# Transformer block on eight cores: up units cast in the back projection, moved reciprocals and low parts, products of ones in seven waits of TensorE

### Which function is being tuned?

```python
def reference(x, mem, ...):
    h = rmsnorm(x, norm_mix_pre)
    y = hybrid_mixer(h, w_in, ...)            # stick-breaking attention, RG-LRU, spatial gating, then @ w_out
    x = x + rmsnorm(y, norm_mix_post)
    h = rmsnorm(x, norm_xa_pre)
    y = memory_cross_attention(h, rmsnorm(mem, norm_mem), w_q, w_kv, w_o)
    x = x + rmsnorm(y, norm_xa_post)
    h = rmsnorm(x, norm_ffn_pre)
    y = conv_gated_ffn(h, w_up, conv_w, conv_b, w_down)
    return x + rmsnorm(y, norm_ffn_post)
```

### What was edited?

1. `idle_products` multiplies the 128 x 128 tile of ones by itself, into a PSUM bank whose content is not used. It stands at these waits: before and after the first unit's wait of the own projections (10, 6 and 4 products), at the end of that stage (5), in the fourth slot of `attention` (5), at the end of `attention` (3), and, at both joins, 9 products ahead of the first weight units and 2 more behind each of the first four tiles.
2. In the back projection (`out`) the high and low parts of up units 0 and 1 are made in the last two rounds; the results go to four PSUM banks in turn instead of two; three quarters of the third out unit's products come ahead of the last quarter of the first two.
3. In the softmax tail VectorE makes the low parts of the probabilities ahead of the peaks of the last head, and the low parts of the sums ahead of the unit's low part; ScalarE reads the sums ahead of the table load.
4. Four of the first chunk's eight low parts move from the end of the own projections to the start of `attention`; the last chunk's decay, bracket and root move out of the slots of chunk 7 into slots behind them; one reciprocal and one unit's low part take other places; the wait for the last memory values moves behind the second out unit.

```diff
+def idle_products(nc, C, bank, n):
+    for _ in range(n):
+        nc.tensor.matmul(bank[:, 0:P], C["ones"][:, :], C["ones"][:, :], start=True, stop=True)
...
                 value(0)
-                for k in range(KD):
+                for k in range(KD // 2):
                     dve.wait_ge(n1_hi, k + 1)
...
+                pe.wait_ge(made, 2)
+                idle_products(nc, C, PS[:, 7], 10)
+                pe.wait_ge(x_in[0], 16)
+                idle_products(nc, C, PS[:, 7], 6)
                 first = W.unit(pe, P)
+                idle_products(nc, C, PS[:, 7], 4)
                 for k in range(2):
...
                 part(7)
+                idle_products(nc, C, PS[:, 2], 5)
...
         N = ChunkNorm(nc, S, C, B)
-        h_hi, h_lo, h_used = sem("h_hi"), sem("h_lo"), sem("h_used")
+        h_hi, h_lo, h_used, first_lo = sem("h_hi"), sem("h_lo"), sem("h_used"), sem("first_lo")
         own_head_in, headed = sem("own_head_in"), sem("headed")
...
         CONVOLVED = [(c + 1, s) for c in range(NC - 2) for s in (1, 2)] + [(NC - 2, 7), (NC - 2, 8), (NC - 1, 3), (NC - 1, 4)]
-        DECAYED = [(c + 1, 6) for c in range(NC - 2)] + [(NC - 1, 2), (NC - 1, 7)]
-        ROOTED = [(c + 1, 7) for c in range(NC - 2)] + [(NC - 1, 3), (NC - 1, 8)]
-        SWEPT = [(c + 2, 1) for c in range(NC - 3)] + [(NC - 2, 8), (NC - 1, 4), (NC, 1)]
+        DECAYED = [(c + 1, 6) for c in range(NC - 2)] + [(NC - 1, 2), (NC, 0)]
+        ROOTED = [(c + 1, 7) for c in range(NC - 2)] + [(NC - 1, 3), (NC, 1)]
+        SWEPT = [(c + 2, 1) for c in range(NC - 3)] + [(NC - 2, 8), (NC - 1, 4), (NC, 2)]
...
                             sp.wait_ge(h_lo, KD * (c - 2))
+                        else:
+                            sp.wait_ge(first_lo, KD // 2)
                         N.load(sp, A, c, c - 2)
...
                         nc.scalar.activation(leave[0:n, g % 2, 0:q, 0:CH], z, ACT.Sigmoid, scale=-SCALE).then_inc(left_out, 1)
-                    if chunk_at(DECAYED, g) is not None:
+                    if it < NC and chunk_at(DECAYED, g) is not None:
                         decaying(chunk_at(DECAYED, g))
...
                         N.root(act, passing_bank(("a", c, 0)), c - 2)
-                    if chunk_at(ROOTED, g) is not None:
+                    if it < NC and chunk_at(ROOTED, g) is not None:
                         rooting(chunk_at(ROOTED, g))
...
                     if g == VALUES:
+                        decaying(NC - 1)
                         W.hi(act, KU + 3)
+                    if it == NC and s == 1:
+                        rooting(NC - 1)
                 W.hi(act, KU + 4)
...
+                for k in range(KD // 2, KD):
+                    nc.vector.scalar_tensor_tensor(out=lo[:, k], in0=x[:, k], scalar=column(C, "mix_pre", k),
+                                                   in1=f32(hi[:, k]), op0=ALU.mult, op1=ALU.subtract).then_inc(first_lo, 1)
+
+                def bracket(c):
+                    dve.wait_ge(squares, c + 1)
+                    nc.vector.scalar_tensor_tensor(out=th[:, :, 0:width(c)], in0=sqr[:, :, 0:width(c)], scalar=1.0,
+                                                   in1=th[:, :, 0:width(c)], op0=ALU.add, op1=ALU.mult).then_inc(prod, 1)
+
                 for g in range(len(slots)):
...
                                                            in1=f32(hi[:, k]), op0=ALU.mult, op1=ALU.subtract).then_inc(h_lo, 1)
+                        if c == NC:
+                            W.lo(dve, 1)
                     if (it, s) == (0, 2):
...
                             .then_inc(scanned, 1)
-                    c = chunk_at(DECAYED, g)
-                    if c is not None:
-                        dve.wait_ge(squares, c + 1)
-                        nc.vector.scalar_tensor_tensor(out=th[:, :, 0:width(c)], in0=sqr[:, :, 0:width(c)], scalar=1.0,
-                                                       in1=th[:, :, 0:width(c)], op0=ALU.add, op1=ALU.mult).then_inc(prod, 1)
+                    if it < NC and chunk_at(DECAYED, g) is not None:
+                        bracket(chunk_at(DECAYED, g))
                     p = part(g)
...
                     if prep(g, 8) == NC:
+                        N.invert(dve, NC - 2)
                         N.scale(dve, nc.vector, 0, NC - 2)
...
                         nc.vector.tensor_copy(B["usum"][:, :, NC - 1 - c:NC - c], th[:, :, n - 1:n]).then_inc(recurred, 1)
-                    if prep(g, 7) is not None:
+                    if prep(g, 7) not in (None, NC):
                         N.invert(dve, prep(g, 7) - 2)
...
                     if g == VALUES:
+                        bracket(NC - 1)
                         W.lo(dve, KU + 3)
...
                             pe.wait_ge(h_lo, KD * (chunk - 2) + k + 1)
+                        elif k >= KD // 2:
+                            pe.wait_ge(first_lo, k - KD // 2 + 1)
                         last = part_products(nc, B, what, tile, bank, hi, lo, k)
...
                         project(part(g))
+                    if (it, s) == (0, 3):
+                        idle_products(nc, C, PS[:, 7], 5)
                     if due(g, 1) is not None:
...
                         .then_inc(folded, 1)
+                idle_products(nc, C, PS[:, 6], 3)
...
                 exponent(3)
+                read(2)
                 table(ACT.Sqrt)
-                read(2)
                 p_cast(3)
...
                     W.hi(act, BACK + n + 3)
+                    F.hi(act, n - KD + 3)
                     act.wait_ge(W.used, BACK + n + 1)
-                    J2.square(PS[:, n % 2, 0:T], n)
+                    J2.square(PS[:, n % 4, 0:T], n)
                 J2.root(act)
...
                 J1.invert(dve)
+                p_rest(2)
                 peaks(3)
                 W.lo(dve, BACK + 2)
-                p_rest(2)
                 normalize(3)
+                read(2)
                 W.lo(dve, BACK + 3)
-                read(2)
                 p_rest(3)
...
                     W.lo(dve, BACK + n + 3)
-                    J2.evict(dve, PS[:, n % 2, 0:T], n)
+                    F.lo(dve, n - KD + 3)
+                    J2.evict(dve, PS[:, n % 4, 0:T], n)
                 J2.on_vector(dve, F, 3)
...
                     last.then_inc(W.used, 1)
-                    if n == 0:
+                    if n == 1:
                         pe.wait_ge(kv_lo, KU + MT * VG)
...
                 def first_three(J, W, bank, freed, again):
+                    idle_products(nc, C, again, 9)
                     units = [W.unit(pe, P) for u in range(2)]
...
                         tile(1, k)
+                        if k < KD // 2:
+                            idle_products(nc, C, again, 2)
                         if k == KD // 2:
...
                             pe.wait_ge(q_lo, KD - 1 + n)
+                        elif n < 4:
+                            pe.wait_ge(raised, TN * XH)
                         else:
-                            J2.freed(pe, n - 1)
+                            J2.freed(pe, n - 3)
                     wh, wl = early[n]
...
                     for k in range(k0, k1):
-                        last = products(nc, PS[:, n % 2, 0:T], wh[:, k], wl[:, k], oh[:, k], ol[:, k], k == 0, k == KD - 1)
+                        last = products(nc, PS[:, n % 4, 0:T], wh[:, k], wl[:, k], oh[:, k], ol[:, k], k == 0, k == KD - 1)
                     if k1 == KD:
...
                 apply(3)
+                out(2, 0, 6)
                 out(0, 6, 8)
                 out(1, 6, 8)
+                out(2, 6, 8)
                 for n in range(2, KD):
-                    out(n, 0, KD)
+                    if n > 2:
+                        out(n, 0, KD)
                     if n == 2:
```

### What did one profiled run look like?

How to read it: one execution, slowest core, us unless ns; L and a number is a source line. 1 busy time by engine, 2 the same in 40 slices (tenths; PEclk the granted TensorE clock), 3 DMA queues, 4 the chain that set the end, 5 groups by cost and what they waited for, 6 DMA issues and landing times. The chain is left out here.

```text
span 853.4 us, 17911 instructions; the slowest of 8 cores (852.0 to 853.4 us)
## 1 busy us (share of the span) xinstructions
PE 774.7 (91%) x5678; PEld 727.6 (85%) x5678; DVE 571.4 (67%) x952; ACT 489.3 (57%) x904; POOL 336.6 (39%) x393
## 2 busy tenths in 40 slices
PE   4998899999999999999888798898859999999993
PEld 4997798889889897988777698797849899999993
DVE  5649367778877878788868676666545755666332
ACT  5684264757657584847676554555445666666330
POOL 0167352645445262726233100010204788887002
PEclk9999799999999999999999999899988999999997
DMA  8764201002010101011132275422444455576401
GB/s 252 223 150 98 76 1 50 2 13 65 1 50 2 51 1 51 2 50 32 45 100 90 86 202 171 123 77 74 127 146 148 158 190 191 180 222 222 150 2 50
DMA packets 33290, 83.67 MB, mean 98 GB/s; under 512 B 3488, under 2 KB 16928, under 8 KB 33200
## 3 DMA queue, kind: packets, MB, share of 16 engines
q1 hardware_dynamic: 32112, 81.47, 31.2%
q0 software_dynamic: 1088, 1.06, 0.7%
HBM read 79.36 MB, written 2.11 MB: 95 GB/s over the span
## 5 line engine op out<-in xcount | busy, mean ns | idle before, releaser
L171 PE MATMUL PS<-blk_h_hi,all_res_whi 128*128 128x258 f32 x480 | 141.4, 295 | 18.0 <-DVE all_res_wlo L150 10.3
L173 PE MATMUL PS<-blk_h_hi,all_res_wlo 128*128 128x258 f32 x480 | 138.7, 289 | 0.0
L172 PE MATMUL PS<-blk_h_lo,all_res_whi 128*128 128x258 f32 x480 | 138.7, 289 | 0.0
L1236 DVE TENSOR_TENSOR_SCAN sb_stick<-sb_leave,sb_start 128x514 f32<-128x514 f32 (+1 forms) x71 | 93.0, 1310 | 28.3 <-ACT sb_leave L1143 24.3
L171 PEld LDWEIGHTS PS<-blk_h_hi,all_res_whi 128*128 128x128 f32 x480 | 94.3, 196 | 20.7 <-issue 20.6
L172 PEld LDWEIGHTS PS<-blk_h_lo,all_res_whi 128*128 128x128 f32 x480 | 94.7, 197 | 0.2
L1047 POOL COPY sb_left<-sb_stick 128x2 f32<-128x2 f32 (+1 forms) x71 | 13.1, 184 | 206.9 <-DVE sb_stick L1236 206.9
L173 PEld LDWEIGHTS PS<-blk_h_hi,all_res_wlo 128*128 128x128 f32 x480 | 94.3, 197 | 0.0
L143 ACT ACTIVATE all_res_whi<-all_res_raw 128x1024 fp32r<-128x1024 f32 (+1 forms) x64 | 69.4, 1086 | 30.2 <-PE PS L173 29.7
L171 PE MATMUL PS<-all_h_h,all_res_kw_hi 128*128 128x256 f32 x256 | 74.7, 292 | 1.9 <-ACT sb_u L1093 1.2
L173 PE MATMUL PS<-all_h_h,all_res_kw_lo 128*128 128x256 f32 x256 | 72.4, 283 | 0.0
(11 more groups left out here) (334 smaller groups left out, 2593.9 us busy)
## 6 DMA issues: line engine op xcount, KB each, us to landing
all_res_raw_ffn<-w_up SPq DMA_DIRECT2D x26, 512.0 KB, 4.4
all_res_raw<-w_up SPq DMA_DIRECT2D x18, 512.0 KB, 4.4
all_res_raw<-w_kv SPq DMA_DIRECT2D x16, 512.0 KB, 4.3
all_x_x<-xT SPq DMA_DIRECT2D x7, 1024.0 KB, 7.4
all_res_raw_ffn<-w_down SPq DMA_DIRECT2D x10, 704.0 KB, 5.3
all_res_raw<-w_down SPq DMA_DIRECT2D x6, 704.0 KB, 5.6
all_res_raw<-w_out SPq DMA_DIRECT2D x8, 512.0 KB, 4.3
all_res_raw<-w_q SPq DMA_DIRECT2D x8, 512.0 KB, 3.8
```

The costliest lines, as they stand in the source:

```text
L171: nc.tensor.matmul(out, wh, xh, start=start, stop=False)
L172: nc.tensor.matmul(out, wh, xl, start=False, stop=False)
L173: return nc.tensor.matmul(out, wl, xh, start=False, stop=stop)
L1236: nc.vector.tensor_tensor_scan(flat(stick[:, g % 2]), flat(leave[:, g % 2]), flat(start), 1.0, ALU.mult, ALU.add)\
```

### How fast was the old version?

| what | value |
|---|---|
| median of 3 runs | 855.4 us (854.65 to 857.85) |
| the profiled execution's own time | 854.9 us |
| its span on the slowest core (core 4) | 853.4 us; the eight cores 852.0 to 853.4 us |
| mean granted clock of TensorE, eight cores | 0.966 to 0.970 |
| TensorE busy, matmuls | 774.7 us, 91% of the span |
| VectorE, ScalarE, GpSimd busy | 67%, 57%, 39% |
| TensorE waits for low parts of weights in the tail (line 150) | 14.1 us in 5 waits, the longest 9.6 us |
| TensorE's first wait, for the low part of the first unit | 11.5 us |

### What was predicted before the run?

TensorE is busy for 91% of the span, so time can come only from its waits and lower-clock stretches. Gains of 5 + 2.5 + 0.9 + 2 + 3 = 13.4 us lead to 842.0 us, range 834.5 to 849.0.

### Faster or slower?

Run time went down by 1.2%.

The changed kernel takes 846.98 us (median of four, 846.45 to 906.77), the kernel before beside it 856.62 us. The ratio of the comparable executions is 0.9876, 95% interval 0.9831 to 0.9922: 1.2% faster. The 906.77 us are an execution in which six of the eight cores ran at a lower clock, and the comparison leaves it out.

The account below looks back on a forecast made before the run.

Parts of the forecast that it names:

- the reorders: All of the change but the products of ones, at all their places: forecast to bring 10.4 us together.
- the products of ones: Over all places they fill waits and win back 4 us of lower clock, less 1 us ahead of ready products.
- Early casts of the first up units: Between back projection and first up units: low parts come earlier, the three units end some 5 us earlier; 5 us.
- Softmax tail and back projection: In the softmax tail, VectorE's new order and the third out unit put between take 2.5 us of the waits.
- End of the own projections: There VectorE is busy for 9.90 of 10 us; four low parts moved behind the boundary give 0.9 us.
- The last chunk's decay and the memory values: Moving the last chunk's decay, and the later wait for the memory values, give 2 us together.

### Why was the prediction right in its number, and where its steps failed?

Forecast were 842.0 us with a range of 834.5 to 849.0; measured were 846.98 us. The number came out by two misses that cancel in part: the reorders, forecast at 10.4 us, brought 14.5 us, and the products of ones, forecast at 3 us gained, ended as a loss.

**Main cause.** The gain comes from the reorders, that is from all of the change but the products of ones. With all products of ones left out the kernel took 840.6 us, 14.5 us less than the kernel before on the same chip. The complete change, in a comparison of its own, took 847.0 us against 856.6 us, because there a pair of neighbouring cores ran from 489 to 647 us at a granted clock of 0.81 and ended 10 us behind the six others, which ended near 834 us. Run side by side on one chip, the complete change took 846.2 us, and 837.5 us without the three products of ones just ahead of the second barrier, the one behind `attention`.

**Early casts of the first up units: forecast 5 us, right.** Before, TensorE waited 9.58 us at that join for low parts of weights. Two casts and low parts were made inside the back projection, where ScalarE and VectorE had time, and the stretch from its last product to the second average fell from 22.4 to 16.8 us. With these casts and low parts alone put back behind the norm's root, the changed kernel took 7.1 us more at this place (16.8 to 23.9) and 6.0 us more in the median. That is more than the 5.7 us between the two traces, because the eight products of ones behind the first tiles stand in front of ready work: with the casts late, the time from the first up product to the second average is 12.8 us, where it was 11.3 us in the kernel before.

**Softmax tail and back projection: forecast 2.5 us, right.** From the second average of the join ahead of the tail to the last product of the back projection, 67.6 us became 65.0 us without any product of ones. The 2.13 us wait for low parts of the probabilities went, and so did that of 1.16 us for low parts of the sums and one of 0.62 us for a free PSUM bank; one of 0.59 us for a weight's low part is left.

**From the second barrier to that average: 3.1 us more (70.1 to 67.0 us without any product of ones), of which the forecast had only the memory values.** Their later wait gives 0.6 us (a wait of 1.84 us is gone, one of 1.09 us for a weight's low part is left). Another 1.5 us is a stretch at the half level behind the wait of 1.84 us on core 4 of the kernel before, which core 4 of the changed one doesn't have:

```profile
519.00:524.00 5.00, 5.00 (x29) 4.94 (x29) 2.19 (x4) 0.75 (x3) 0.00 (x0) 0.66 0.76 256
```

It can't be booked as a gain of the reorders: two of the eight cores before were at 1.00 in these microseconds, and with the products of ones alone core 4 was at 1.00 behind a wait of 1.86 us there. The rest, 0.9 us, lies in the join and was not taken apart.

**End of the own projections: forecast 0.9 us, right.** The first product of `attention` starts 0.8 us earlier. With the products of ones alone it starts no earlier, counted from TensorE's wait near 36 us, so the moved low parts give it.

**The last chunk's decay and the memory values: forecast 2 us together, too small.** From the same average early in `attention` to its last transpose 356.3 us became 353.5 us without any product of ones, and the memory values give the 0.6 us above. A wait of 3.13 us for the last transpose fell to 1.01 us, one of 2.64 us for a tile from VectorE to 1.03 us. How much of it is the decay and how much the moved reciprocal was not measured.

**The products of ones: forecast 4 us back less 1 us, net 3 us. This is the step that failed.** Without a pair at 0.81 the size nearly holds: on one chip the changed kernel without the three products ahead of the second barrier took 838.2 us, and without any product of ones 840.6 us, 2.4 us more. The biggest part lies behind the first barrier, where the granted clock was 0.54 in 85 to 92 us and is 1.00: from the first product of `attention` to the same average further on it takes 28.6 us on core 4, and 31.7 us on core 4 of an execution without them. At the very start they gained nothing: 20 products ran the clock up earlier, but four of them stood in front of the first unit, and TensorE reached its next wait at 36.84 us instead of 36.78 us. But the three ahead of the second barrier cost 8.7 us where the chip answered with a pair at 0.81, more than all the others give. The forecast knew the full and the half level alone, so that filling a wait could at worst delay ready work; it had no term for a stretch at 0.81 that costs two cores 10 us. And what the products bring depends on the order around them: added alone to the kernel before, with no pair in eight executions, they made it 2.6 us slower (857.7 against 855.1 us).

**What sets off the lower clock.** In the reordered kernel the three products ahead of the second barrier do, on the chip where both were run. There the changed kernel had a pair at 0.81 in three of four executions and a version with the early casts put back in four of four, while the change without the three had none in four and took 837.5 us, 8.7 us less. By what mechanism is left open. The traces show one difference at this place: without the three the clock dips to the half level behind the barrier (0.52 in 486 to 488 us), with them it stays at 1.00 until it drops to 0.81. That the dip is what protects is argued from this, not shown. The three are neither needed nor enough: the kernel before had a pair in three of seven executions on that chip, in one of 17 on another and in all seven on a further one; the change without the three had two pairs in one of four executions on another chip; and with all products added to the kernel before there was none in eight. The dip had then moved some 10 us ahead of the barrier (0.57 in 473 to 480 us), which fits. With the three alone added to the kernel before, three of ten executions had a pair.

The Trainium skill, page "TensorE: Matmul & The Clock Gate", section "Seeing it yourself", describes a peak-current limit that takes the clock to 13/16, or 81.2%, as a third state beside the two levels. The 0.81 measured here agrees. The page has it on a whole die, held while the load lasts. Here it held two cores of a die while the other two ran the same work at 1.00, and it ended at 647 us with TensorE still busy without a break; the measurement decides.

### What carries over to other kernels?

Cast the first weight units of a stage inside the stage before it, where the casting engines have time: this was worth 6 to 7 us of 855, and the join gained as much without any product of ones. Look at every core, not at the slowest alone, before a cause is named: here six cores showed a gain of 19 us and the metric showed 10. Filling waits to hold the clock has to be priced by the time of all cores over several executions, place by place; three fills just ahead of a barrier, behind which all eight cores start dense work together, removed a dip of 1.5 us here and, on one chip, cost 8.7 us.

### What did the runs show of the hardware that was not expected?

- The 0.81 comes to pairs of neighbouring cores and in stretches of nearly one length: 489 to 647 us in the changed kernel's profile, 492 to 651 us and 90 to 249 us in the same kernel's executions of two other comparisons. The price depends on the place: behind the second barrier a stretch costs the pair 10 us, in `attention` 17 us (415.1 us against 397.7 us on a core of the same execution without one). On the chip where every execution had them, the spans of one execution stand in steps (834, 851, 864 and 876 us).
- At 0.81 the matmuls of 258 columns start every 0.133 us instead of 0.120 us, 11% more, though the clock is 19% lower: at the full level they do not run at the rate of the clock alone.
- Behind the first barrier cores of one execution differ: with all products of ones left out, four had a mean clock of 0.72 to 0.86 in 80 to 92 us and four stayed at 1.00, with the same program. The half level at a given wait is not fixed by the wait's length alone: one of 3.13 us at 476 us in the kernel before had none behind it, and one of 3.15 us at 473 us with the products of ones added had; one of 1.79 us at 670 us before had none, and one of 1.78 us at 649 us in the changed kernel had.
- In the first microseconds of the kernel before (11 to 17 us) the granted clock is recorded as 1.00 while matmuls of 258 columns take 0.42 us each, as they do at the half level, against 0.28 us later. For the start, the duration is to be read and not the clock.
